# Expert steps of two 64-row half tiles, in plain float32, with four weight slots

**Profile.** The page is one execution under the profiler, slowest core; times in us unless marked ns, Lnnn a source line. Parts: engine busy times, 40 slices in busy tenths (PEclk is TensorE's granted clock), DMA queues, the critical chain, the costliest instruction groups (busy, mean ns, idle before and its releaser), DMA issues.

```text
span 1471.3 us, 19446 instructions
## 1 busy us (share of the span) xinstructions
PE 1230.7 (84%) x5449; PEld 826.1 (56%) x5450; DVE 766.1 (52%) x1127; ACT 553.9 (38%) x762; POOL 319.1 (22%) x361
## 2 busy tenths in 40 slices
PE   4879999999999679978897998268989899889920
PEld 1324444446666446654545886257777777777710
DVE  4773332111101688744434543848754747888747
ACT  3541101000000356542323222047744647787633
POOL 0020100010000112101330001015642424545324
PEclk9999999999999899998977998569999999999965
DMA  8991200011000201219854113238845857787545
GB/s 257 372 351 66 77 27 29 29 48 44 25 19 0 62 23 50 77 35 343 290 183 154 44 43 117 91 134 314 318 177 204 304 192 299 288 334 295 207 172 185
DMA packets 80780, 230.92 MB, mean 157 GB/s; under 512 B 16309, under 2 KB 28853, under 8 KB 68405
## 3 DMA queue, kind: packets, MB, share of 16 engines
q1 hardware_dynamic: 61152, 187.07, 35.2%
q0 software_dynamic: 19568, 43.09, 8.6%
HBM read 220.54 MB, written 34.21 MB: 173 GB/s over the span
## 4 chain that ended last, share of the span: by engine, by line
PE 61%; DVE 12%; DMA 9%; issue 7%; ACT 5%; DVEq 2%; POOL 2%; SPq 1%; ACTq 1%; POOLq 0%
PE psum L518 22%; PE psum L571 13%; PE psum L599 12%; DMA xg<-h_scratch,gidx 4%; PE psum L617 2%; DMA wada<-in_w_ada_dram 2%; DVE xgL L1522 2%; PE psum L672 2%; PE psum L626 2%; ACT pexp L938 1%; DVEq L338 1%; PE psum L660 1%; PE psum L709 1%; PE psum L805 1%; PE psum L751 1%
## 5 line engine op out<-in xcount | busy, mean ns | idle before, releaser
L571 PE MATMUL psum<-wqkv,hT 128*128 128x512 f32 (+1 forms) x432 | 188.7, 597 | 0.0
L599 PE MATMUL psum<-hT,wcv 128*128 128x352 f32 x576 | 170.9, 459 | 0.0
L1514 DVE TENSOR_TENSOR wguL<-wgu,wguH 128x2048 fp32r<-128x2048 f32 x64 | 146.7, 2294 | 41.6 <-ACT wguH L1056 39.3
L518 PE MATMUL psum<-wguH,xgH 128*128 128x512 f32 x320 | 131.3, 410 | 32.2 <-DVE xgL L1522 32.2
L599 PEld LDWEIGHTS psum<-hT,wcv 128*128 128x128 f32 x576 | 109.3, 190 | 60.6
L571 PEld LDWEIGHTS psum<-wqkv,hT 128*128 128x128 f32 (+1 forms) x432 | 78.2, 183 | 104.0 <-issue 104.0
L1056 ACT CAST wguH<-wgu 128x2048 fp32r<-128x2048 f32 x64 | 120.4, 1911 | 22.1 <-issue 10.0
L518 PE MATMUL psum<-wguH,xgL 128*128 128x512 f32 x320 | 127.1, 397 | 0.0
L518 PE MATMUL psum<-wguL,xgH 128*128 128x512 f32 x320 | 127.0, 397 | 0.0
L617 PE MATMUL psum<-kT,qz 128*128 128x512 f32 (+3 forms) x192 | 76.9, 515 | 19.7 <-ACT pexp L938 18.4
L518 PEld LDWEIGHTS psum<-wguH,xgH 128*128 128x128 f32 x320 | 61.5, 192 | 49.5 <-issue 37.8
(11 more groups left out here) (274 smaller groups left out, 2306.4 us busy)
## 6 DMA issues: line engine op xcount, KB each, us to landing
wgu<-in_w_gate_dram SPq DMA_DIRECT2D x32, 1024.0 KB, 5.0
wgu<-in_w_up_dram SPq DMA_DIRECT2D x32, 1024.0 KB, 7.6
wdn<-in_w_down_dram SPq DMA_DIRECT2D x32, 1024.0 KB, 7.4
wada<-in_w_ada_dram SPq DMA_DIRECT2D x24, 1024.0 KB, 8.3
kseq<-in_cache_k_dram SPq DMA_DIRECT2D x64, 256.0 KB, 3.7
vseq<-in_cache_v_dram POOLq DMA_DIRECT2D x64, 256.0 KB, 3.4
yg<-y_scratch SPq DMA_DIRECT2D x16, 512.0 KB, 5.2
wqkv<-in_w_in_dram SPq DMA_DIRECT2D x1, 6144.0 KB, 23.8
```

Of the source, the lines that this page charges most:

```text
L518: ins = mm(out, r32(x(c)), r32(w(c)), start=(begin and c == 0 and k == 0), stop=(end and c == chunks - 1 and k == 2))
L571: last = mm(psum[0:n, 2 + j, :], hT[:, c, P * t:P * t + n], wqkv[:, c, AW * j:AW * j + AW], start=(c == 0), stop=(c == DC - 1))
L599: last = mm(psum[:, 3 * (n % 2) + j, 0:TB], wcv[i % 2][:, c, j, :], hT[:, c, TB * tb:TB * tb + TB], start=(c == 0), stop=(c == DC - 1))
L1514: TT(r32(wguL[slot][:, g, :, :]), wgu[slot][:, g, :, :], wguH[slot][:, g, :, :], ALU.subtract).then_inc(S["wguL_done"], 1)
```

**Old kernel.**

- time, median of 3: 1472.34 us
- span of the profiled execution: 1471.3 us
- PE busy over the span: 1230.7 us (84%)
- DVE, ACT, POOL busy: 766.1, 553.9, 319.1 us
- row gathers of the expert stage: 40, issued from 956.8 to 1381.1 us
- their time from issue to landing, min/median/max: 2.1/8.2/11.0 us
- expert weights loaded: 32 x 3 DMAs of 1024 KB
- 1240 to 1300 us: PE, DVE, ACT busy: 53.36, 50.59, 45.31 us of 60.00, granted clock 1.00
- 1240 to 1300 us: DMA: 305 GB/s, share 0.81; slices between 0 and 437 GB/s

**Reference program.**

```python
# t: the 1056 tokens, (1056, 1024); combine: weight of each token for each expert, 2 of 32 nonzero
for e in range(N_EXPERTS):                                  # 32
    hid = jax.nn.silu(t @ w_gate[e]) * (t @ w_up[e])        # w_gate, w_up: (1024, 256)
    out = out + combine[:, e:e + 1] * (hid @ w_down[e])     # w_down: (256, 1024)
```

**Modification.** Rows are now counted in half tiles of 64. One step takes two half tiles in turn, whichever experts they belong to; each half is the stationary operand of its own 64 columns of TensorE and writes its own 64 rows of PSUM. The products are plain float32 matmuls, so the splits into lead and rest, and their tiles, are gone. The space holds four whole-expert weight slots, three of them filled before the routing plan is done, and the kernel picks the slots of a step by a cascade of branches over 8 cases. Everything else of a step (gathered rows, hidden rows, result rows, PSUM of gate and up) has one buffer instead of two. The loop has one step per turn. The diff, cut to its core (the routines that made leads and rests on ScalarE and VectorE are left out; they are deleted without replacement):

```diff
-MAXT = 2 * TOK // P + NE
-MAXT += MAXT % 2
-TCOLS = MAXT + 2
+HT = P // 2
+MAXS = (2 * TOK // HT + NE + 1) // 2
+TCOLS = MAXS + 2
+HCOLS = 2 * MAXS + 2
+SLOTS = 4
...
+        WSLOT = (O_W, O_W + 24 * K, O_W + 72 * K, O_W + 48 * K)
+        wgu = [at(f"wgu{i}", o, [P, 2, DC, FE]) for i, o in enumerate(WSLOT)]
+        wdn = [at(f"wdn{i}", o + 16 * K, [P, FC, D]) for i, o in enumerate(WSLOT)]
+        gidx = at("gidx", O_MA + 1024, [P, 1], I32)
+        sidx = at("sidx", O_MA + 1088, [P, 1], I32)
+        xg = at("xg", O_R + 21 * K, [P, D])
+        xT = at("xT", O_R + 25 * K, [P, DC, P])
+        th = at("th", O_R + 29 * K, [P, FE])
+        gated = at("gated", O_R + 30 * K, [P, FE])
+        hid = at("hid", O_R + 31 * K, [P, FE])
+        hidT = at("hidT", O_R + 32 * K, [P, FC, P])
+        yrow = at("yrow", O_MA + 12 * K, [P, D])
...
             with eng.Fori(0, mid) as m:
-                for b in range(2):
-                    step(2 * m + (2 + b), b, m + 1, False, 2)
-            for b in range(2):
-                step(2 * mid + (2 + b), b, mid + 1, False, 1 - b)
-
-        def expert_of(eng, j):
-
-            return eng.value_load(plan[0:1, bass.ds(j, 1)], min_val=0, max_val=NE - 1)
-
-        def step_of(e, before):
-
-            return (e - before + NE) & 1
-
-        def in_slot(eng, e, body, new=1):
-
-            for slot in range(2):
-                bit = (e + (1 - slot)) & 1
-                with eng.If(((bit + new) >> 1) > 0):
-                    body(slot)
+                step(m + 2, 2, 2)
+            step(mid + 2, 2, 1)
+            step(mid + 3, 2, 0)
+
+        def expert_of(eng, half):
+
+            return eng.value_load(plan[0:1, bass.ds(half, 1)], min_val=0, max_val=NE - 1)
+
+        def in_slots(eng, ea, eb, body):
+
+            for hi in range(2):
+                with eng.If((((ea >> 1) + (1 - hi)) & 1) > 0):
+                    for lo in range(2):
+                        with eng.If(((ea + (1 - lo)) & 1) > 0):
+                            for far in range(2):
+                                with eng.If(((eb - ea + (1 - far)) & 1) > 0):
+                                    sa = 2 * hi + lo
+                                    body(sa, (sa + far) % SLOTS)
...
+            def load_gate_up(e):
+                s = e % SLOTS
+                sp.dma_start(wgu[s][:, 0, :, :], gate_v[e]).then_inc(S[f"wgu_in{s}"], 16)
+                sp.dma_start(wgu[s][:, 1, :, :], up_v[e]).then_inc(S[f"wgu_in{s}"], 16)
+
+            def load_down(e):
+                s = e % SLOTS
+                sp.dma_start(wdn[s][:, :, :], down_v[e]).then_inc(S[f"wdn_in{s}"], 16)
 
             sp.wait_ge(W["x1_done"], 2 * NT)
-            load_gate_up(0, 0)
+            for e in range(SLOTS - 1):
...
+                load_gate_up(e)
+                load_down(e)
...
+            for e in range(SLOTS, NE):
+                a = INC + e - SLOTS
+                steps = (sp.value_load(plan[0:1, a:a + 1], min_val=1, max_val=2 * MAXS - 1) + 1) >> 1
+                sp.wait_ge(W["gu_ps"], steps)
+                load_gate_up(e)
+                sp.wait_ge(W["y_ps"], steps)
+                load_down(e)
...
-            def down_products(j, b, first):
-                e = expert_of(pe, j)
-                def products(slot):
-                    if not first:
-                        pe.wait_ge(W["y_done"], j)
-                    pe.wait_ge(W["hidL_done"], j + 1)
-                    pe.wait_ge(W["wdnL_done"], e + 1)
+            def down_products(j, again):
+                ea, eb = expert_of(pe, 2 * j), expert_of(pe, 2 * j + 1)
+                if again:
+                    pe.wait_ge(W["y_done"], j)
+                pe.wait_ge(W["hidT_sb"], j + 1)
+
+                def products(sa, sb):
+                    pe.wait_ge(W[f"wdn_in{sa}"], 16 * (ea >> 2) + 16)
+                    if sb != sa:
+                        pe.wait_ge(W[f"wdn_in{sb}"], 16 * (eb >> 2) + 16)
                     for n in range(2):
                         a = slice(512 * n, 512 * n + 512)
-                        last = three_passes(psum[:, 5 + n, :], lambda c: hidH[b][:, c, :], lambda c: hidL[b][:, c, :],
-                                            lambda c: wdnH[slot][:, c, a], lambda c: wdnL[slot][:, c, a], FC)
+                        for c in range(FC):
+                            mm(psum[0:HT, 5 + n, :], hidT[:, c, 0:HT], wdn[sa][:, c, a], start=(c == 0), stop=(c == FC - 1))
+                            last = mm(psum[HT:P, 5 + n, :], hidT[:, c, HT:P], wdn[sb][:, c, a], start=(c == 0), stop=(c == FC - 1))
                     last.then_inc(S["y_ps"], 1)
 
-                in_slot(pe, e, products)
-
-            def expert_products(j, b, i, first, left):
-                e = expert_of(pe, j)
-                def products(slot):
-                    pe.wait_ge(W["xgL_done"], j + 1)
-                    pe.wait_ge(W["wguL_done"], 2 * e + 2)
-                    three_passes(psum[:, 2 + b, :].rearrange("p (g n) -> p g n", g=2), lambda c: xgH[b][:, c, :], lambda c: xgL[b][:, c, :],
-                                 lambda c: wguH[slot][:, :, c, :], lambda c: wguL[slot][:, :, c, :], DC).then_inc(S["gu_ps"], 1)
-
-                in_slot(pe, e, products)
+                in_slots(pe, ea, eb, products)
+
+            def expert_products(j, before, left):
+                ea, eb = expert_of(pe, 2 * j), expert_of(pe, 2 * j + 1)
+                pe.wait_ge(W["xT_sb"], j + 1)
+
+                def products(sa, sb):
+                    pe.wait_ge(W[f"wgu_in{sa}"], 32 * (ea >> 2) + 32)
+                    if sb != sa:
+                        pe.wait_ge(W[f"wgu_in{sb}"], 32 * (eb >> 2) + 32)
+                    for c in range(DC):
+                        for lo, s in ((0, sa), (HT, sb)):
+                            last = mm(psum[lo:lo + HT, 2, :].rearrange("p (g n) -> p g n", g=2), xT[:, c, lo:lo + HT],
+                                      wgu[s][:, :, c, :], start=(c == 0), stop=(c == DC - 1))
+                    last.then_inc(S["gu_ps"], 1)
+
+                in_slots(pe, ea, eb, products)
                 if left:
-                    pe.wait_ge(W[f"xg_in{1 - b}"], 16 * (i + 1 + b))
-                    gather_transposes(1 - b)
-                if not (first and b == 0):
-                    down_products(j - 1, 1 - b, first)
+                    pe.wait_ge(W["xg_in"], 16 * j + 32)
+                    gather_transposes()
+                if before:
+                    down_products(j - 1, before == 2)
                 pe.wait_ge(W["hid_done"], j + 1)
                 for c in range(FC):
-                    last = tr(psum[:, 4, P * c:P * c + P], hid[b][:, c:FE:FC], ident)
+                    last = tr(psum[:, 4, P * c:P * c + P], hid[:, c:FE:FC], ident)
                 last.then_inc(S["hidT_ps"], 1)
 
-            pe.wait_ge(W["xg_in0"], 16)
-            gather_transposes(0)
+            pe.wait_ge(W["xg_in"], 16)
+            gather_transposes()
             expert_steps(pe, expert_products, mid)
-            down_products(2 * mid + 3, 1, False)
+            down_products(mid + 3, True)
...
+            def expert_copies(j, before, left):
                 act.wait_ge(W["gu_ps"], j + 1)
-                A(th[b][:, :], psum[:, 2 + b, 0:FE], ACT.Tanh, scale=0.5).then_inc(S["th_done"], 1)
+                if before:
+                    act.wait_ge(W["hid_done"], j)
+                A(th[:, :], psum[:, 2, 0:FE], ACT.Tanh, scale=0.5).then_inc(S["th_done"], 1)
                 if left:
                     act.wait_ge(W["xgT_ps"], j + 2)
-                    lead_rows(1 - b)
-                if first and b == 0:
-                    lead_down(0, 0)
-                else:
-                    e = expert_of(act, j)
-                    in_slot(act, e, lambda slot: lead_down(slot, e >> 1), step_of(e, expert_of(act, j - 1)))
-                if not (first and b == 0):
-                    copy_y(j - 1, 1 - b, i - 1 + b, not first)
+                    copy_xT()
+                if before:
+                    copy_y(j - 1, before == 2)
                 act.wait_ge(W["hidT_ps"], j + 1)
-                nc.scalar.copy(r32(hidH[b][:, :, :]), psum[:, 4, 0:FE].rearrange("p (c n) -> p c n", c=FC)).then_inc(S["hidH_done"], 1)
+                nc.scalar.copy(hidT[:, :, :], psum[:, 4, 0:FE].rearrange("p (c n) -> p c n", c=FC)).then_inc(S["hidT_sb"], 1)
...
-            for q in range(1, (TOK + P - 1) // P):
-                link(STT(R["nt"], R["cnt"], float(P * q), R["nt"], ALU.is_gt, ALU.add))
+            link(TS(R["cnt"], R["cnt"], float(HT - 1), None, ALU.add))
+            link(nc.vector.tensor_copy(halves_i[:, :], R["cnt"]))
+            link(TS(halves_i[:, :], halves_i[:, :], 6, None, ALU.logical_shift_right))
+            link(nc.vector.tensor_copy(R["nt"], halves_i[:, :]))
+            link(TS(R["nt"], R["nt"], 1.0, None, ALU.max))
...
+            def expert_gates(j, before, left):
                 dve.wait_ge(W["th_done"], j + 1)
```

(173 more changed lines are left out.)

18 lines of the change are left out of this document (removed).

**After the run.** New time over old: 1.008, so slower.

The kernel with the change takes 1485.95 us, the median of 5 runs, against 1472.72 us before: a ratio of 1.008, 95% interval [1.0057, 1.0102]. It is 13 us slower, where 60 us less were forecast.

A forecast was written before the change was run, and what follows sets the result against it. TensorE was taken to set the expert stage's pace: 1472 us, less 440 for 40 old steps, plus 388 for 25 steps of 15.5 us, less a few, gives 1415; expected 1412 us, between 1368 and 1455.

The forecast's parts named there:

- That column tiles run side by side: Expert stage, TensorE: a pair of 64-column float32 matmuls costs 0.88 us or a little more, the price of about one.
- The cost of a step: Expert stage: 12.1 us of work plus 3.4 us for register loads and branch tests, 15.5 us per step.
- The number of steps: Expert stage: 33 half tiles filled plus half of one wasted per expert, 49 in all or 25 steps, from 40.
- The weights: Expert stage transfers: weights and rows, 118 MB, take 275 us at 430 GB/s or 387 us at 305, coming close.
- The gather in a single buffer: Expert stage: its 8.2 us, with 2 us of GpSimd ahead, just fits behind 11 us of work.
- An earlier start of the stage: Before the expert stage: planning loses a few microseconds and the stage starts with weights in place.
- The strongest way to be slower: Expert stage: 64-column pairs run one after the other, 264 us more, about 1680 us; chance of slower 0.07.

**Why the prediction was wrong.**

The main cause of the measured outcome is the wait for gate and up weights of two small experts in one step, asked for behind the wait for down products: 80.0 us of idle TensorE in 8 waits of up to 13.7 us, and about 15 us more in the products behind them. With an eighth of the bytes loaded, and the down weights asked for two experts later, neither is there, and the kernel took 1391.2 us in place of 1486.0. With the order alone changed, all bytes loaded, it took 1423.5 us; with an eighth of the bytes in the old order, 1426.8 us.

- **That column tiles run side by side: right.** The prediction took 0.88 us for a pair of 64-column float32 matmuls from a stage where four 32-column tiles did so. The halves start 0.01 us apart and a pair takes 0.88 us. The Trainium skill, page "TensorEngine Tiling (Array Packing)", section "Theoretical Speedup", gives up to 2x for a dimension of 64 or less; the trace agrees, with two matmuls in 0.88 us, where 24 float32 matmuls of 128 columns took 20.8 us before the change, 0.87 us each.
- **The cost of a step: right in its work, wrong in one term, 15.5 us forecast, 12.7 to 13.0 measured.** 3.4 us were added to 12.1 of work for register loads and six branch tests ahead of each set of products. They do take that long: in the run without weight waits, 3.6 us from the first register load to the first down product (1090.94 to 1094.57 us). But TensorE's sequencer does them while the products and transposes before are still running, and gaps of 0.3 to 1.2 us were what remained. The term was too large by about 2.5 us a step, 62 us over 25 steps, to the slow side; it hid the other error in the sum. When the gather landed late, in the run with the later down loads, they came into the open after all and cost 14 us.
- **The number of steps: 25 forecast, 27 measured.** Half a half tile wasted per expert is the average for large, even counts. Here 17 of 32 experts have at most 28 rows and two have just over 64, and these waste more than half of one: 53 half tiles, not 49, or two steps of 13 us more. The forecast's own sum with 27 steps of 13.0 us gives 1383 us, near the 1391.2 of the run without weight waits.
- **The weights: the step that failed.** The prediction divided the 118 MB of the whole stage by 430 and by 305 GB/s, got 275 to 387 us beside 388 us of steps, concluded that the transfers "come close", and put nothing for them into its sum. An average over the stage says nothing of single steps. Before the change a tile of 128 rows belonged to one expert, so that a step of 11 us asked for 3.1 MB at most; packing two half tiles doubled that to 6.3 MB in 13 us, 484 GB/s, in seven late steps, above the 417 GB/s that one core held over 95 us in the run with the later down loads. When each step was forced to hold one expert, 39 steps long, no wait that the profile puts to weights remained and the kernel took 1538.1 us, 147 us over the 1391.2 without waits for its 12 more steps.
- **The order of the load queue was not looked at.** In it each expert's down load waits until the last down products on its slot are done, and these stand a whole set of gate and up products later in TensorE's order. The second expert's gate and up loads are behind it. The trace shows it: nothing is asked for while TensorE runs products and down products (from 1300.7 to 1321.2 us in one case), then six loads in a burst, then a wait of 10 to 14 us while the DMA engines work, and then they stand still in turn. With two new experts in a step the chain products, down products, load, products closes, and steps of 24.3 to 27.5 us come of it. With four slots the data could have been asked for earlier: with the down loads two experts later the same steps took 14 to 18 us. The Trainium skill, page "DMA: Bandwidth & Descriptors", section "Anatomy of one DMA — SWDGE (gpsimd) path", says that a DMA engine never waits on a semaphore; the issuing sequencer does, ahead of dispatch. The trace agrees for this queue, which is SyncE's: it issued nothing while it waited for the down products, which ended at 1321.1 us; the down load left at 1321.17 and the gate and up loads behind it at 1322.20 and 1322.57.
- **The gather in a single buffer: right.** The forecast was that it just fits behind a step. TensorE waited for it only at the start of the stage (7.7 us; the kernel before had 10.9), since it landed in 4.4 us in the median.
- **An earlier start of the stage: not seen.** Three experts' weights were in place, but the first products began at 966.5 us, as before (966.7), behind the first gather, which left at 957.8 us and for which TensorE waited 7.7 us.
- **The strongest way to be slower was the wrong one.** It was put on pairs that run one after the other, 1680 us. The pairs ran side by side; the loss came from the loads, which were named as close but given no time of their own.

The parts add up. Without waits for weights the kernel is at 1391 us; 80.0 us of waits and 15 us of slower products make 1486, the measured 1486.0. With an eighth of the bytes in the old order, 27.3 us of waits and 14 us of slower products make 1432, measured 1426.8. In every version with the change the first three sets of gate and up products and the last one also stand behind 2.3 to 5.2 us each that the profile calls issue; their cause stays open.

The clock explains the slower products. In the window view of the kernel with the change (length, busy us of PE, PEld, DVE, ACT and POOL with counts, granted clock, DMA share, GB/s):

```profile
1060.00:1235.00 175.00, 165.24 (x784) 62.44 (x784) 11.42 (x28) 37.16 (x55) 33.18 (x56) 1.00 0.67 252
...
1257.00:1400.00 143.00, 84.93 (x342) 30.24 (x344) 5.05 (x12) 14.80 (x22) 12.07 (x20) 0.78 0.63 249
```

While TensorE works without holes the granted clock is 1.00, its level of 2.4 GHz. In the stretch with waits it is 0.78 on average, a mix of the levels 1.2 and 2.4 GHz, and 32 records of gate and up products take 8.5 to 10.1 us there instead of 7.09. The same view of three single sets of products, one before the waits and two behind them:

```profile
1207.24:1214.30 7.06, 7.06 (x33) 2.32 (x33) 0.00 (x0) 0.64 (x2) 1.20 (x2) 1.00 0.58 207
1257.13:1267.20 10.07, 10.07 (x33) 2.93 (x33) 0.00 (x0) 0.00 (x0) 0.00 (x0) 0.70 0.61 257
1335.31:1343.80 8.49, 8.49 (x33) 2.58 (x33) 0.00 (x0) 0.00 (x0) 0.00 (x0) 0.83 0.58 246
```

Time times granted clock is 7.0 to 7.1 us in all three, so the clock alone accounts for the slower products. The DMA rates of the two long stretches are nearly the same, 252 and 249 GB/s, which is why averages over the stage hid the trouble.

**What to carry to other kernels.**

When a change packs more work units into one step, work out the bytes that the worst step asks for, with the real distribution of the data, and not the mean of the stage. In a load queue with waits, put down for each load what it waits for and what stands behind it: a load held by a late product holds all loads behind it, whatever free slots they have. Idle time in TensorE has to be charged with the slower matmuls behind it, and these come in full after a wait of 4 us too. An engine's sequencer that runs ahead hides register loads and branches, but only while nothing that it waits for is late: ask of each change in the transfers whether that lead stays.

**What the runs showed of the hardware.**

- TensorE's sequencer hid most of the cascade of branches: two register loads of 0.30 us and up to six tests of 0.15 us stand before each set of products, 3.2 to 4.0 us with all that goes with them, and while weights and gather came in time the gap before it was at most 1.2 us, outside the first and last steps of the stage. With the down loads two experts later and the gather landing in 7.9 instead of 4.4 us, gaps of 0.2 to 2.6 us stood before ten sets of down products.
- The lower clock costs about as much after a short wait as after a long one: 1.6 to 3.0 us in each of six late steps after waits of 3.7 to 4.8 us, 1.4 to 3.0 us after waits of 10 to 14 us. After a wait of 0.87 us the products took the full-speed 7.09 us.
- With its queue never empty, one core held 417 GB/s over 95 us, gathers and scatters among the loads. The Trainium skill, page "DMA: Bandwidth & Descriptors", section "Bandwidth", gives 425 GB/s for one transfer of 16 MB; 417 is close to it. Before the change the stretch from 1240 to 1300 us had 305 GB/s, so there was room.
